# Three schedule moves in one kernel: pace of the expert gate builds, the r projection ahead of the attention scores, and the weight conversions started later

## What was changed

It has three parts. In the expert stage the 32 builds of a tile are put on 26 steps in place of 32 (five builds in four steps); tile A's transposes move from step 41 to 40 and its exponential from 37 to 36, tile B's from 90 to 95 and from 85 to 91. In the mixer the projection r and its SiLU come ahead of the attention scores and of the first state product; the spatial mixing moves ahead of that product, which now waits for the SiLU (it takes the same PSUM banks), and the projection g_a follows the state update without a SiLU before it; some scratch tiles change places for this. The conversions begin at prefix group 4 in place of 0: 8 pairs are issued in the prefix and 24 in mixer tiles 1 to 15, where it was 12 and then 20 in tiles 0 to 15.

```diff
--- before.py
+++ after.py
@@ -21,6 +21,7 @@
 NPRE = 0
 NGP = 12
 NX = 6
+CVT0 = 4
 TT = 256
 NB = 2
 NBUF = 3
@@ -35,10 +36,12 @@
     PROG[IDA + 1 + _n // 8].append(_n)
     PROG[IDB + 1 + _n // 12].append(32 + _n)
 
-STA, STB = 41, 90
-EXA, EXB = 37, 85
-GAT = {STA + 4 + _g: _g for _g in range(32)}
-GAT.update({STB + 4 + _g: 32 + _g for _g in range(32)})
+STA, STB = 40, 95
+EXA, EXB = 36, 91
+GAT = [[] for _ in range(128)]
+for _g in range(32):
+    GAT[STA + 4 + _g * 4 // 5].append(_g)
+    GAT[STB + 4 + _g * 4 // 5].append(32 + _g)
 
 
 class Mem:
@@ -205,7 +208,7 @@
     wgb = alloc("wgb", [128, 8, 1024], BF16)
     xtb = [alloc("xt%d" % i, [128, D], F32) for i in range(2)]
     Fs = [alloc("F%d" % i, [128, D], F32) for i in range(4)]
-    xn, t2_, t1_, u_, gv_ = Fs[0], Fs[0], Fs[1], Fs[2], Fs[3]
+    xn, t2_, t1_, u_, gv_ = Fs[1], Fs[0], Fs[1], Fs[2], Fs[3]
     hTb = [alloc("hT%d" % i, [128, 8, 128], BF16) for i in range(2)]
     v_bf = alloc("v_bf", [128, D], BF16)
     alrT = alloc("alrT", [17, 128], F32)
@@ -844,7 +847,8 @@
                 if g >= 2:
                     e.wait_ge(q_xh, 4 * (g - 1))
                 e.tensor_tensor(out=rstdg[g % 2][:], in0=ssg[g % 2][:, 4:8], in1=neghalf[:, 0:4], op=ALU.pow).then_inc(q_rstd, 1)
-                cvt(e, g)
+                if g >= CVT0:
+                    cvt(e, g - CVT0)
             end_phase(e, 2)
 
         def cvt(e, g):
@@ -1017,24 +1021,28 @@
                 e.wait_ge(d_late["wgb"], 32)
                 pe_proj(e, hT, W2a, wgb, 0)
                 pe_proj(e, hT, W2b, wgb, 512).then_inc(m_gb, 1)
+                e.wait_ge(p_vsb, NPRE + i + 1)
+                e.wait_ge(d_late["wr_"], 32)
+                pe_proj(e, hT, W1[:, 0:512], wr, 0)
+                pe_proj(e, hT, W1[:, 512:1024], wr, 512).then_inc(m_r, 1)
                 e.wait_ge(p_kt, NPRE + i + 1)
                 e.wait_ge(m_qd, i + 1)
                 e.wait_ge(m_ki, i + 1)
                 for h in range(4):
                     ins = e.matmul(PA[:, h * 128:(h + 1) * 128], lhsT=ki[:, h, :], rhs=qd[:, h, :], start=True, stop=True)
                 ins.then_inc(m_AT, 1)
-                e.wait_ge(p_vsb, NPRE + i + 1)
+                e.wait_ge(m_sgb, i + 1)
+                e.wait_ge(m_vln, m_vln0 + i + 1)
+                for g in range(8):
+                    ins = e.matmul(W2[:, g * 128:(g + 1) * 128], lhsT=WsT[:, g, :], rhs=vln[:, g * 128:(g + 1) * 128], start=True, stop=True)
+                ins.then_inc(m_s, 1)
+                e.wait_ge(m_silu, i + 1)
                 for h in range(4):
                     ins = e.matmul(W1v[:, h, :], lhsT=ktail[0:64, h * 128:(h + 1) * 128], rhs=v_bf[0:64, h * 256:(h + 1) * 256], start=True, stop=True)
                 ins.then_inc(m_kv, 1)
                 if i + 1 < NT:
                     e.wait_ge(m_eG, i + 1)
                     xtrans(i + 1, 1)
-                e.wait_ge(m_sgb, i + 1)
-                e.wait_ge(m_vln, m_vln0 + i + 1)
-                for g in range(8):
-                    ins = e.matmul(W2[:, g * 128:(g + 1) * 128], lhsT=WsT[:, g, :], rhs=vln[:, g * 128:(g + 1) * 128], start=True, stop=True)
-                ins.then_inc(m_s, 1)
                 e.wait_ge(m_ATm, i + 1)
                 e.wait_ge(m_q01, i + 1)
                 e.wait_ge(m_Sb0, i + 1)
@@ -1051,10 +1059,6 @@
                 if i + 1 < NT:
                     xtrans(i + 1, 0)
                 e.wait_ge(m_S, 2 * i + 2)
-                e.wait_ge(d_late["wr_"], 32)
-                pe_proj(e, hT, W1[:, 0:512], wr, 0)
-                pe_proj(e, hT, W1[:, 512:1024], wr, 512).then_inc(m_r, 1)
-                e.wait_ge(m_silu, i + 1)
                 e.wait_ge(d_late["wga"], 32)
                 pe_proj(e, hT, W1[:, 0:512], wga, 0)
                 pe_proj(e, hT, W1[:, 512:1024], wga, 512).then_inc(m_ga, 1)
@@ -1064,7 +1068,7 @@
 
         def act_mixer(e):
             W0v = W0.rearrange("p (h v) -> p h v", h=4)
-            t1v = t1_[:].rearrange("p (h v) -> p h v", h=4)
+            osqj = [expnG[:, 0:256], expnG[:, 256:512], lbuf[:, 0:256], lbuf[:, 256:512]]
             PBv = PB.rearrange("p (h t) -> p h t", h=4)
             e.wait_ge(q_Ss, 1)
             e.activation(out=Sb0[:], in_=S_f[:], func=AF.Copy).then_inc(m_Sb0, 1)
@@ -1072,7 +1076,7 @@
             def square(i):
                 e.wait_ge(m_x[i % 2], m_x0 + 16 * (i // 2 + 1))
                 if i >= 2:
-                    e.wait_ge(m_t1, i - 1)
+                    e.wait_ge(m_mrg, i - 1)
                 e.activation(out=xn[:], in_=xtb[i % 2][:], func=AF.Square, accum_out=ss[:, 0:1]).then_inc(p_sq, 1)
 
             def modulate(i):
@@ -1116,18 +1120,18 @@
                 e.wait_ge(m_gb, m_gb0 + i + 1)
                 e.wait_ge(m_vln, m_vln0 + i + 1)
                 e.activation(out=gv_[:], in_=W2, func=AF.Sigmoid).then_inc(m_sgb, 1)
+                e.wait_ge(m_r, i + 1)
+                e.activation(out=t2_[:], in_=W1, func=AF.Sigmoid).then_inc(m_sr, 1)
                 e.wait_ge(m_S, 2 * i + 1)
                 e.activation(out=Sb1[:], in_=S_f[:], func=AF.Copy).then_inc(m_Sb1, 1)
                 if i + 1 < NT:
                     modulate(i + 1)
                 e.wait_ge(m_o, i + 1)
                 for h in range(4):
-                    ins = e.activation(out=t1v[:, h, :], in_=W0v[:, h, :], func=AF.Square, accum_out=ss[:, 2 + h:3 + h])
+                    ins = e.activation(out=osqj[h], in_=W0v[:, h, :], func=AF.Square, accum_out=ss[:, 2 + h:3 + h])
                 ins.then_inc(m_osq, 1)
                 e.wait_ge(m_S, 2 * i + 2)
                 e.activation(out=Sb0[:], in_=S_f[:], func=AF.Copy).then_inc(m_Sb0, 1)
-                e.wait_ge(m_r, i + 1)
-                e.activation(out=t2_[:], in_=W1, func=AF.Sigmoid).then_inc(m_sr, 1)
                 e.wait_ge(m_ga, i + 1)
                 e.wait_ge(m_on, i + 1)
                 e.activation(out=t2_[:], in_=W1, func=AF.Sigmoid).then_inc(m_sga, 1)
@@ -1196,6 +1200,8 @@
                 e.wait_ge(m_AT, i + 1)
                 e.tensor_tensor(out=ATm[:], in0=PA.rearrange("p (h t) -> p h t", h=4),
                                 in1=maskU[:].unsqueeze(1).to_broadcast([128, 4, 128]), op=ALU.mult).then_inc(m_ATm, 1)
+                e.wait_ge(m_sr, i + 1)
+                e.tensor_tensor(out=t2_[:], in0=W1, in1=t2_[:], op=ALU.mult).then_inc(m_silu, 1)
                 if i + 1 < NT:
                     norm(i + 1)
                 e.wait_ge(p_dec, NPRE + i + 1)
@@ -1213,8 +1219,6 @@
                     modulate(i + 1)
                 e.wait_ge(m_osq, i + 1)
                 e.tensor_scalar(out=ss[:, 2:6], in0=ss[:, 2:6], scalar1=1.0 / 256.0, scalar2=EPS, op0=ALU.mult, op1=ALU.add).then_inc(m_ovar, 1)
-                e.wait_ge(m_sr, i + 1)
-                e.tensor_tensor(out=t2_[:], in0=W1, in1=t2_[:], op=ALU.mult).then_inc(m_silu, 1)
                 e.wait_ge(m_s, i + 1)
                 for g in range(8):
                     ins = e.scalar_tensor_tensor(out=u_[:, g * 128:(g + 1) * 128], in0=W2[:, g * 128:(g + 1) * 128],
@@ -1248,17 +1252,17 @@
             for i in range(NT):
                 e.wait_ge(m_lvar, m_lvar0 + i + 1)
                 e.tensor_tensor(out=rstd[:, 6:7], in0=ss[:, 6:7], in1=neghalf[:, 0:1], op=ALU.pow).then_inc(m_lrstd, 1)
-                for g in range(NGP + i * 5 // 4, NGP + (i + 1) * 5 // 4):
+                for g in range(NGP - CVT0 + max(i - 1, 0) * 24 // 15, NGP - CVT0 + i * 24 // 15):
                     cvt(e, g)
                 e.wait_ge(m_qd, i + 1)
                 e.tensor_copy(out=q0[:, :, 0:64], in_=qd[:, :, 0:64])
                 e.tensor_copy(out=q1[:, :, 64:128], in_=qd[:, :, 64:128]).then_inc(m_q01, 1)
                 if i + 1 < NT:
                     xrstd(i + 1)
+                e.wait_ge(m_silu, i + 1)
+                e.tensor_tensor(out=t2_[:], in0=t2_[:], in1=gnwB[:], op=ALU.mult).then_inc(m_gn, 1)
                 e.wait_ge(m_ovar, i + 1)
                 e.tensor_tensor(out=rstd[:, 2:6], in0=ss[:, 2:6], in1=neghalf[:, 0:4], op=ALU.pow).then_inc(m_orstd, 1)
-                e.wait_ge(m_silu, i + 1)
-                e.tensor_tensor(out=t2_[:], in0=t2_[:], in1=gnwB[:], op=ALU.mult).then_inc(m_gn, 1)
                 e.wait_ge(m_us, i + 1)
                 e.wait_ge(m_sgb, i + 1)
                 e.tensor_tensor(out=u_[:], in0=u_[:], in1=gv_[:], op=ALU.mult).then_inc(m_usg, 1)
@@ -1759,9 +1763,8 @@
                         act_index(e, 2 * T + 2, Gps[0])
                     if step == STB:
                         act_index(e, 2 * T + 3, Gps[0])
-                    if step in GAT:
-                        g = (T + 1) * NG + GAT[step]
-                        act_evict(e, g, Gps[g % 2])
+                    for g in GAT[step]:
+                        act_evict(e, (T + 1) * NG + g, Gps[g % 2])
                 if step == 5 and T:
                     square(T - 1)
             square(NBLK - 1)
@@ -1806,9 +1809,8 @@
                             pe_index(e, 2 * T + 2, Gps[0])
```

(5 more changed lines are left out.)

## What the kernel has to compute

```python
proj = einsum('btd,de->bte', modulate(rms_norm(x, norm1_w), shift1, scale1), w_in)
q, k, v, r, a_lr, su, sv, g_a, g_b = split(proj)
o = rms_norm(gla_chunked(q, k, v, log_a), gla_norm_w)   # scan over chunks of 64, state S per head
o_gla = o * silu(r)
o_sgu = gelu(su) * (W_s layer_norm(gelu(sv)) + b_s)     # 128x128 causal mixing, 8 groups
merged = sigmoid(g_a) * o_gla + sigmoid(g_b) * o_sgu
x = x + gate1 * einsum('bte,ed->btd', merged, w_out)

# peer: 8 heads, 128x128 product keys, top 16 of each head
h2 = modulate(rms_norm(x, norm2_w), shift2, scale2)
s1, s2 = scores of (h2 @ w_q) against keys1, keys2      # top 16 of each, then top 16 of the sums
y2[t] = sum over chosen experts e of softmax(score)[t, e] * gelu(h2[t] . down[e]) * up[e]
x = x + gate2 * y2
return rms_norm(x, final_norm_w)
```

## Baseline

| | before |
|---|---|
| time, median of 3 (lowest to highest) | 3987.34 us (3982.14 to 4233.53) |
| profiled execution, its own time | 3974.49 us |
| its span on the slowest core | 3972.9 us (cores 3936.8 to 3972.9) |
| TensorE busy | 3152.0 us, 79% |
| VectorE / ScalarE / GpSimd busy | 54% / 35% / 29% |
| chain that ended last, by engine | PE 46%, DVE 22%, DMA 14%, issue 7%, ACT 7%, POOL 4% |
| prefix, mixer, routing, experts begin about | 150, 548, 1440, 1821 us |

### Its profile

The page is one execution under the profiler, slowest core; times in us unless marked ns, Lnnn a source line. Parts: engine busy times, 40 slices in busy tenths (PEclk is TensorE's granted clock), DMA queues, the critical chain, the costliest instruction groups (busy, mean ns, idle before and its releaser), DMA issues.

```text
span 3972.9 us, 70158 instructions; the slowest of 8 cores (3936.8 to 3972.9 us)
## 1 busy us (share of the span) xinstructions
PE 3152.0 (79%) x22306; PEld 2071.6 (52%) x22660; DVE 2136.1 (54%) x5446; ACT 1409.8 (35%) x2762; POOL 1160.3 (29%) x1320
## 2 busy tenths in 40 slices
PE   1378856887887746657989889899899898998998
PEld 1233323444444436555656666566566565665665
DVE  5456613444433424363775766748858758578400
ACT  0155513444444425542332333333323323323322
POOL 0010011222222210001433434344344343443433
PEclk9999968999999968778999999999999999999999
DMA  9788556342424254226868878789789698797897
GB/s 271 185 161 166 99 79 112 63 87 52 89 53 84 59 119 125 93 70 198 290 228 274 285 228 289 242 268 283 241 277 300 225 286 279 235 298 244 272 311 251
DMA packets 234580, 771.87 MB, mean 194 GB/s; under 512 B 39905, under 2 KB 52321, under 8 KB 221938
## 3 DMA queue, kind: packets, MB, share of 16 engines
q1 hardware_dynamic: 132290, 397.60, 33.7%
q10 hardware_dynamic: 81584, 283.67, 19.5%
q0 software_dynamic: 20352, 86.09, 13.7%
HBM read 815.61 MB, written 104.86 MB: 232 GB/s over the span
## 4 chain that ended last, share of the span: by engine, by line
PE 46%; DVE 22%; DMA 14%; issue 7%; ACT 7%; POOL 4%; DVEq 0%; another core or an unknown queue 0%; ACTq 0%; SPq 0%; POOLq 0%
PE P L1802 14%; PE P L1823 14%; PE P L937 5%; DMA xin<-xpre 4%; PE P L1439 3%; PE P L1468 3%; DMA wbuf<-w_ada 3%; DVE R L1570 2%; DMA ubuf<-scr_up 2%; DMA dbuf<-scr_down 2%; DVE iu L1516 2%; DVE iu L1504 2%; DVE R L1508 2%; DMA R<-scr_sc 2%; PE P L962 1%
## 5 line engine op out<-in xcount | busy, mean ns | idle before, releaser
L1784 POOL TENSOR_TENSOR Wb<-Ab,G 128x256 bf16<-128x256 bf16 x1024 | 864.0, 845 | 1318.8 <-ACT Ab L1752 1294.4
L1802 PE MATMUL P<-h2b,dbuf 128*128 128x256 bf16 x8192 | 1080.6, 276 | 66.1 <-ACT Ab L1752 45.5
L1823 PE MATMUL P<-ubuf,Wb 128*128 128x512 bf16 x3837 | 1031.1, 384 | 72.8 <-DMA ubuf<-scr_up 34.2
L1802 PEld LDWEIGHTS P<-h2b,dbuf 128*128 128x128 bf16 x8192 | 809.1, 99 | 395.0 <-issue 86.8
L1752 ACT ACTIVATE Ab<-P 128x256 bf16<-128x256 f32 x1024 | 390.8, 383 | 1322.8 <-PE P L1802 1295.5
L1823 PEld LDWEIGHTS P<-ubuf,Wb 128*128 128x128 bf16 x4096 | 386.0, 99 | 330.6 <-issue 80.7
L1600 DVE TENSOR_TENSOR p2oh<-iota_b,idxR 128x1024 bf16<-128x1024 bf16 x256 | 401.6, 1569 | 0.0
L1599 DVE TENSOR_TENSOR p1w<-iotaX,idxR 128x1024 bf16<-128x1024 bf16 x256 | 179.4, 701 | 379.2 <-PE P L1439 359.6
L1357 ACT ACTIVATE G<-P 128x512 bf16<-128x512 f32 x512 | 303.8, 593 | 49.3 <-PE P L1439 49.0
L1439 PE MATMUL P<-p2oh,p1w 128*128 128x128 bf16 x2048 | 222.9, 235 | 71.4 <-ACT G L1357 71.4
L1439 PEld LDWEIGHTS P<-p2oh,p1w 128*128 128x128 bf16 x2048 | 196.1, 150 | 88.2 <-issue 83.0
(11 more groups left out here) (276 smaller groups left out, 3989.1 us busy)
## 6 DMA issues: line engine op xcount, KB each, us to landing
ubuf<-scr_up ACTq DMA_DIRECT2D x512, 512.0 KB, 5.4
dbuf<-scr_down SPq DMA_DIRECT2D x512, 512.0 KB, 5.0
scr_down<-downT POOLq DMA_DIRECT2D x32, 1024.0 KB, 13.7
scr_up<-up POOLq DMA_DIRECT2D x32, 1024.0 KB, 19.2
xin<-xpre SPq DMA_DIRECT2D x48, 512.0 KB, 22.2
scr_sc<-sc SPq DMA_DIRECT2D x16, 1024.0 KB, 5.0
R<-scr_sc SPq DMA_DIRECT2D x16, 1024.0 KB, 9.4
wbuf<-w_ada ACTq DMA_DIRECT2D x6, 2048.0 KB, 21.4
```

The source lines that it names most:

```text
L1784: e.tensor_tensor(out=Wb[n % NSL][:], in0=Ab[n % NSA][:], in1=Gb[T % 2][:, i2, :], op=ALU.mult).then_inc(x_W, 1)
L1802: ins = e.matmul(Aps[n % 2], lhsT=dbuf[blk % NBUF][:, j, ch, :], rhs=h2b[T % 2][:, ch, :], start=(ch == 0), stop=(ch == 7))
L1823: ins = e.matmul(W01[tt][:, hf * 512:(hf + 1) * 512], lhsT=Wb[m % NSL][:, tt * 128:(tt + 1) * 128], rhs=ubuf[blk % NBUF][:, j, hf * 512:(h ...
```

## Forecast, written ahead of the run

The prediction took TensorE to bound the expert stage, where it should run through. Experts 99, prefix with mixer tile 0 23 and mixer 24 sum to 146 us, so 3987 - 146 = 3841 us, between 3790 and 3895 us 8 times in 10.

## On the chip

Run time went down by 3.4%.

The changed kernel takes 0.966 of the time of the one before (95% interval 0.963 to 0.969), 3.4% less. Its profiled execution took 3847.75 us, where that of before took 3974.49 us.

The account below looks back on a forecast made before the run.

Parts of the forecast that it names:

- The direction: Whole kernel: faster by over 2% at chance 0.92, within 2% at 0.07, slower by over 2% at 0.01.
- the main mechanism: Expert stage: TensorE no longer stands still for tile B's search, twice in each of seven blocks; 136 us gained with clock.
- the mixer's first tile: Mixer, tile 0: one conversion less there gives about 5 us.
- the time at the lower clock in the expert stage: Expert stage, around tile B's pair of waits: 4 us of clock a block regained, in seven blocks.
- the stall: Expert stage, tile B's search: 15.5 us of TensorE waits a block go; tile A's earlier transposes cost 12 us.
- the weight stream: Expert stage: fewer pauses leave less time to refill three buffers, so waits for weights grow; 25 us taken off.
- the prefix: Prefix: four groups without conversions give about 18 us.
- the first tile's waits: Expert stage, tile A: transposes one step earlier cost 7 x 1.7 = 12 us.
- The mixer's later tiles: Mixer: output product about 4 us later, shorter chain to the merge; net about 1.5 us a tile, 24 us over 16.
- The rival by which the closer one-hots and builds would starve on VectorE: Expert stage: VectorE starves, weight stream limits; mixer costs 3 us a tile; about 4000 us, no separate chance given.

## Looking back

### Where the prediction held, and which of its steps failed

**The main cause.** The kernel is 3.4% faster mainly because TensorE, which bounds the expert stage, no longer waits for VectorE's search of the block's second token tile. In the mean of the cores its waits for the searches fell from 108.5 us (75.8 at the index transposes, 32.7 behind a Gelu that waited for the exponential's input) to 20.7 us, and the stage shortened by 90.0 us. With the expert part of the change put alone into the kernel before, the stage shortened by 91.3 us. With the second tile's transposes and exponential put back to their old steps in the changed kernel, 22.9 us of the 90.0 were lost and 67.1 kept. So the larger part comes with the denser builds: the 32 of a tile take 25 steps in place of 32 (25, not the 26 that the description of the change gives), VectorE waits less for them to free its buffers (81.8 us after 255.7 in the stage), and its search of the second tile ends 9.4 us sooner after that of the first. The rest comes from TensorE asking five steps later.

**What failed.** The direction and the main mechanism held. The step that had the path wrong is the mixer's first tile, forecast to gain 5 us, which lost 2.5. The term with the largest miss in size is the time at the lower clock in the expert stage, put at 28 us and measured at 16.0. The terms for the stall, the weight stream and the prefix missed by 8 to 12 us each, and the routing was put at nothing. That the whole came near, 132.4 us in the mean of the cores for 146, is in part luck, as misses of both signs cancelled.

**The stall: right in kind, too large.** It was forecast that about 15.5 us of waits in each of seven blocks would go and that the first tile's waits, asked for one step earlier, would grow by 12 us: 7 x 15.5 - 12 = 96.5 us net. In the mean of the cores 97.0 us went (13.9 a block) and the first tile's waits grew by 9.2 us, from 11.5 to 20.7, net 87.8 us. The 15.5 us were taken from core 6 and counted ScalarE's wait of 7 us at the exponential as TensorE's. TensorE stood 6.5 us a block behind that Gelu on core 6 and 4.7 us in the mean of the cores. That VectorE would be ready some 11 us sooner was right for core 6 with the exponential at its old step (11.0 us); over all cores it was 9.4 us, and with the later exponential of the change 6.4 us.

**The clock term: too large.** 4 us a block, 28 us in all, were to come back as time at the lower clock. TensorE's busy time in the stage fell from 1946.3 to 1930.3 us for the same products, so this term measured 16.0 us. The granted clock of the stage rose from 0.966 to 0.981, and the time at half clock fell from 143.3 to 76.2 us. Around the second tile's transposes (25 us before to 30 us after) it fell from 98.4 to 3.0 us, but around the first tile's it rose from 8.1 to 19.2, and elsewhere in the stage from 36.8 to 54.0. The forecast counted the first and left out the other two. One block shows the cost: behind the first tile's wait of 5.17 us four matmuls take 1.92 us where they take 1.03. The Trainium skill, "TensorE: Matmul & The Clock Gate", section "What's actually happening", says that the array's clock is gated by how busy it has been recently, between 1.2 and 2.4 GHz. The two durations, nearly two to one after a wait, agree with that.

**The weight stream: right in kind, too large.** With fewer pauses the waits for expert weights were to grow by 25 us. They grew from 49.6 to 62.9 us, by 13.3. This miss made up for most of the clock term's, so the stage came out at 90.0 where 99 was forecast.

**The prefix: right in kind, too small.** Four groups without conversions were to give 18 us; the mixer began 25.8 us earlier, and 26.8 us with the conversions moved alone. The term was sized from TensorE's busy time in one stretch. It left out that the pipeline fills faster: in the mean of the cores the second group began 16.2 us earlier, as its loads no longer queue beside two conversions, and the next three groups gained 4.1 us each. On core 6 a 512 KB token load landed in 5.3 us without conversions and in 22.7 us beside them in the same stretch. The Trainium skill, "DMA: Bandwidth & Descriptors", section "Issuing engines are not separate DMA queues", says that transfers from all issuing engines run on the same 16 DMA engines and interleave. The two landing times agree: loads issued by SyncE were slowed by conversions issued by GpSimd.

**The mixer's first tile: wrong sign, and the path was wrong.** It was to gain 5 us from one conversion less. It took 101.0 us after 98.5. With the conversions moved alone it did gain, 2.9 us; with the mixer reordered alone it lost 2.3 us. In the old order the last thing that TensorE waits for in this tile is the load of g_a's weights, which landed 87.5 us after the mixer's start, and 83.7 us with the conversions moved. In the new order r comes before the attention scores, so TensorE waits for r's weights instead, 7.6 us in the mean of the cores. They land at about 73 us in all these kernels, and the whole rest of the tile, 28 us, comes behind them. So the earlier landing of g_a's weights is of no use there: g_a starts at 91.0 us.

**The mixer's later tiles: right.** A delay of about 4 us before the output product and a shorter chain to the merge were to net 1.5 us a tile. Measured are +4.1 and -5.65 us, 1.55 us a tile, 23.3 us over fifteen. Part is given back to the clock: the projection g_a took 4.65 us after 3.82 in the mean, and on core 6 five successive tiles have it at 6.5 us in place of 3.61 and last 51.2 us, as long as before.

**The sum.** 146 us were forecast. The four stages give 25.8 + 20.0 - 3.4 + 90.0 = 132.4 us in the mean of the cores, and the profiled execution shortened by 126.7 us, as the slowest core counts. The routing stage's 3.4 us were not forecast; the three kernels with one part each have 1.0 to 2.3 us more there than before, and the cause stays open. The rival by which the closer one-hots and builds would starve on VectorE did not come: on core 6 VectorE's wait for the builds to free its buffers fell from 260.6 to 87.8 us, but it did not reach zero.

### What to carry to other kernels

Where a second engine prepares work that the bounding engine collects at fixed steps, compare for each hand-over when it is ready and when it is asked for. The cure has two ends: speed up what the helper waits for before it starts, and ask later, as far as the last consumer allows. Before a transfer that nobody needs yet is issued early, look at what lands slower beside it, above all while a pipeline fills. Count the wait of the bounding engine itself, as a helper's wait of 7 us can reach it as 4.7. Before an operand is wanted earlier, look when its load lands in the first round. And in this kernel a wait of some microseconds on TensorE cost more than its length, since the work behind it ran at half speed for a while; the waits that grew brought part of that back.

### What was not expected of the hardware

- Beside casting copies from DRAM to DRAM a 512 KB load took four times as long to land, 21.6 us after 5.3, while the core moved only about 160 GB/s, less than the 270 to 300 GB/s of the expert stage. The DMA engines were busy 87 to 91% of the time, so their time was used up at a little over half of those GB/s.
- The lower clock could settle in a repeating pattern. On core 6 of the changed kernel five mixer tiles one after the other had the projection g_a at 6.5 us, with 17.6 us for that part of each, while later tiles with the same instructions and almost the same waits before it had 3.6 us.
